# MLP of a transformer block: the remainders of the down tiles made one by one between the next group's activations

### Which function is being tuned?

```python
def first_block(x, ...):
    for l in range(DEPTH):
        ...
        h = rms_norm(x, norm_mlp_g[l]) * (1.0 + scale_f) + shift_f
        x = x + gate_f * (jnp.square(jax.nn.relu(h @ w_mlp_up[l])) @ w_mlp_down[l])
    return x
```

### What does the change do?

In `high_down` and `low_down` the splits of the four down tiles stood behind the splits of the four coefficients, and ahead of the activations of the next group. Now each of the four down tiles is split just ahead of one of the next group's four activations (ScalarE: the high part, `high_v`) and of one of its four squarings (VectorE: the remainder, `low_v`). The last group, which no activation follows, keeps its four down tiles together.

```diff
-            def high_down(g):
+            def high_coef(g):
                 act.wait_ge(v_done, g * KB + KB)
                 for j in range(G):
...
                 act.wait_ge(v_here, g * 16 + 16)
+
+            def high_v(j):
+                step(act.copy(E.v[:, HI, j], E.raw_v[:, j]))
+                act.sem_inc(v_high, 1)
+
+            def activations(g, more, beside=True):
                 for j in range(G):
-                    step(act.copy(E.v[:, HI, j], E.raw_v[:, j]))
-                    act.sem_inc(v_high, 1)
-
-            def activations(g, more):
-                for j in range(G):
+                    if beside:
+                        high_v(j)
                     act.wait_ge(u_done, g * G + (G + j + 1))
...
-            def low_down(g):
+            def low_coef(g):
...
+            def low_v(g, j):
+                dve.wait_ge(v_high, g * G + (j + 1))
+                step(dve.tensor_tensor(E.v[:, LO, j], E.raw_v[:, j], E.v[:, HI, j], ALU.subtract))
+                dve.sem_inc(v_ready, 1)
+
+            def scales(g, more, beside=None):
                 for j in range(G):
-                    dve.wait_ge(v_high, g * G + (j + 1))
-                    step(dve.tensor_tensor(E.v[:, LO, j], E.raw_v[:, j], E.v[:, HI, j], ALU.subtract))
-                    dve.sem_inc(v_ready, 1)
-
-            def scales(g, more):
-                for j in range(G):
+                    if beside is not None:
+                        low_v(beside, j)
                     dve.wait_ge(activated, g * G + (G + j + 1))
                     step(dve.tensor_tensor(E.act[:, j], E.act[:, j], E.act[:, j], ALU.mult))
...
             with dve.Fori(0, GROUPS - 2) as g:
-                low_down(g)
-                scales(g + 1, True)
+                low_coef(g)
+                scales(g + 1, True, g)
                 adds(g, True)
```

More of the change, by code:

```diff
@@ L1148, in _ @@
                 high_u(0, j)
-            activations(0, True)
+            activations(0, True, False)
             step.again()
             with act.Fori(0, GROUPS - 2) as g:
-                high_down(g)
+                high_coef(g)
                 activations(g + 1, True)
                 step.again()
-            high_down(GROUPS - 2)
+            high_coef(GROUPS - 2)
             activations(GROUPS - 1, False)
-            high_down(GROUPS - 1)
+            high_coef(GROUPS - 1)
+            for j in range(G):
+                high_v(j)
             for m in range(KB):
@@ L1210, in _ @@
             with dve.Fori(0, GROUPS - 2) as g:
-                low_down(g)
-                scales(g + 1, True)
+                low_coef(g)
+                scales(g + 1, True, g)
                 adds(g, True)
                 step.again()
-            low_down(GROUPS - 2)
-            scales(GROUPS - 1, False)
+            low_coef(GROUPS - 2)
+            scales(GROUPS - 1, False, GROUPS - 2)
             adds(GROUPS - 2)
-            low_down(GROUPS - 1)
+            low_coef(GROUPS - 1)
+            for j in range(G):
+                low_v(GROUPS - 1, j)
             adds(GROUPS - 1)
```

### Where does the old version spend its time?

One profiled execution on the slowest core, in us unless ns is written; L12 is line 12 of the kernel. 1 busy time (PEld: TensorE's weight loads), 2 busy tenths in 40 slices (PEclk: granted clock), 3 DMA queues, 4 the chain that ended last, 5 costly groups with the idle time before them and its releaser, 6 DMA issues. The chain is left out here.

```text
span 4543.0 us, 52480 instructions
## 1 busy us (share of the span) xinstructions
PE 3698.2 (81%) x17647; PEld 3060.5 (67%) x17647; DVE 2714.9 (60%) x5515; ACT 1486.5 (33%) x2569; POOL 462.3 (10%) x456
## 2 busy tenths in 40 slices
PE   0688899699858888968777887965266999999999
PEld 0566777577646677756666655655255999999998
DVE  6565424456545653346765745549995666666766
ACT  1344434322224443422222433421132333333332
POOL 0000000100000000001000210131001222222222
PEclk9899999899979999989888988987698999999999
DMA  7211122245211111224431200010057777778776
GB/s 291 75 51 35 43 75 84 104 164 172 82 57 56 46 39 62 80 80 160 144 138 37 81 32 5 24 58 32 21 143 247 286 279 269 289 253 289 268 278 211
DMA packets 259644, 583.87 MB, mean 129 GB/s; under 512 B 116080, under 2 KB 135280, under 8 KB 256880
## 3 DMA queue, kind: packets, MB, share of 16 engines
q1 hardware_dynamic: 208320, 395.09, 25.1%
q0 software_dynamic: 51120, 186.14, 12.1%
HBM read 551.55 MB, written 29.62 MB: 128 GB/s over the span
## 5 line engine op out<-in xcount | busy, mean ns | idle before, releaser
L313 PE MATMUL ps<-mix_w,mix_h 128*128 128x384 f32 (+1 forms) x2304 | 538.8, 384 | 94.3 <-DVE mix_w L726 75.0
L2809 PE MATMUL ps<-peer_h,peer_u 128*128 128x384 f32 x3072 | 561.5, 338 | 35.8 <-DVE peer_u L2907 29.4
L2809 PEld LDWEIGHTS ps<-peer_h,peer_u 128*128 128x128 f32 x3072 | 544.3, 189 | 46.1 <-DVE peer_u L2907 29.6
L313 PEld LDWEIGHTS ps<-mix_w,mix_h 128*128 128x128 f32 x2304 | 425.6, 197 | 200.5 <-DVE mix_w L726 82.8
L2820 PE MATMUL ps<-peer_v,peer_coef 128*128 128x512 f32 x2304 | 547.8, 391 | 0.0
L1084 PE MATMUL ps<-mix_h,mlp_u 128*128 128x512 f32 x1536 | 387.9, 416 | 177.5 <-DVEq L1175 177.5
L2820 PEld LDWEIGHTS ps<-peer_v,peer_coef 128*128 128x128 f32 x2304 | 430.6, 188 | 85.3
L1084 PEld LDWEIGHTS ps<-mix_h,mlp_u 128*128 128x128 f32 x1536 | 311.4, 204 | 253.0 <-DVEq L1175 185.1
L1095 PE MATMUL ps<-mlp_coef,mlp_v 128*128 128x512 f32 x1536 | 354.8, 392 | 19.5 <-DVEq L1185 19.5
L726 DVE TENSOR_TENSOR mix_w<-mix_raw,mix_w 128x1024 fp32r<-128x1024 f32 (+1 forms) x164 | 185.3, 1145 | 278.6 <-ACT mix_w L526 278.1
L1095 PEld LDWEIGHTS ps<-mlp_coef,mlp_v 128*128 128x128 f32 x1536 | 290.9, 190 | 81.1 <-DVEq L1185 20.3
(11 more groups left out here) (506 smaller groups left out, 5948.6 us busy)
## 6 DMA issues: line engine op xcount, KB each, us to landing
peer_raw_u<-in_u_tiles SPq DMA_DIRECT2D x128, 512.0 KB, 11.7
peer_raw_v<-in_v_tiles SPq DMA_DIRECT2D x128, 512.0 KB, 11.6
mlp_tiles<-in_w_ada POOLq DMA_DIRECT2D x96, 512.0 KB, 3.7
mix_raw<-in_w_rest SPq DMA_DIRECT2D x68, 512.0 KB, 3.6
mlp_raw_u<-in_w_up SPq DMA_DIRECT2D x64, 512.0 KB, 5.9
mlp_raw_v<-in_w_down SPq DMA_DIRECT2D x16, 2048.0 KB, 8.2
set_ring<-in_w_ada SPq DMA_DIRECT2D x48, 512.0 KB, 8.8
mix_raw<-in_w_a SPq DMA_DIRECT2D x48, 512.0 KB, 4.2
```

Of the source, the lines that this page charges most:

```text
L313: last = pe.matmul(proj(u, n_cols), M.H[:, x, k, b * P:(b + 1) * P], V.w[:, y, i % SLOTS_W, k % 2 * n_cols:(k % 2 + 1) * n_cols], start=k ...
L2809: last = pe.matmul(bank(M.ps, 6 + t % 2, DENSE), Q.u[:, x, t % 4, k * P:(k + 1) * P], Q.h[:, y, k, 0:DENSE], start=k + n == 0, stop=k == K ...
```

### How fast was the old version?

| what | before |
| --- | --- |
| median of 3 runs | 4538.53 us (4538.3 to 4539.97) |
| the profiled execution's own time | 4544.65 us |
| its span | 4543.0 us |
| busy over the span: PE / PE weight loads / DVE / ACT / POOL | 81% / 67% / 60% / 33% / 10% |
| 850 to 1450 us: PE busy, granted clock, DMA | 491.55 of 600 us, 0.90, 118 GB/s |
| 2000 to 2100 us: PE busy, granted clock, DMA | 62.51 of 100 us, 0.80, 165 GB/s |
| 2100 to 2440 us: PE busy, granted clock, DMA | 261.16 of 340 us, 0.87, 130 GB/s |
| up matmuls (L1084), 1536 | mean 416 ns; PE idle before them 177.5 us |
| down matmuls (L1095), 1536 | mean 392 ns; PE idle before them 19.5 us |

### What was expected?

TensorE sets the MLP pace except where it waits for VectorE. About 41 us from layer one, 25 from six layer-two gaps and about 7 from its first: together about 73 us, giving 4465 us, between 4452 and 4485.

### What happened to the run time?

The edit saved 1.7% of the run time.

The changed kernel took 4460.08 us (median of 4, 4457.59 to 4467.34) against 4539.25 us before (median of 4): a ratio of 0.9826, 95% interval 0.9809 to 0.9843. It is 79 us faster.

What follows compares the result with a forecast made beforehand.

Steps and rivals of the forecast that it cites:

- The gap of layer one: First-layer MLP: TensorE's 3.72 us idle stretch before the third up tile closes; seven gaps, slow start included, give about 41 us.
- The fourth down remainder: MLP, VectorE: the last moved down remainder ends about half a microsecond before the down matmuls need it.
- The slow matmuls: First-layer MLP: 48 up matmuls after the idle stretch, 13.5 us instead of 11.0, should return to full speed.
- the same 4.1 us: Second-layer MLP: three quarters of VectorE's 5.35 us remainder block moves behind, so the 13.16 us gap shrinks to about 9.
- two weight sums beside each addition: Second-layer MLP: VectorE does two weight sums per tile and comes late anyway, so about 9 us of gap stays.
- The collision of loads: MLP: down-tile load, issued about 9 us later, meets modulation and up loads; 7.3 MB per group at 165 GB/s, 44 us.
- The strongest way to a slower kernel: MLP: colliding loads make six groups 12 us longer each, ending near 4580 us; chance of slower 0.03.

### Why was the prediction right?

The main cause: TensorE stood idle before the third up tile of every group, until VectorE had made that tile's remainder (the raw value less its rounded high part), and three of the four down remainders that VectorE made ahead of it now come behind it. With none, one (the changed kernel), two, three and four (the kernel before) down remainders ahead of the third up tile, the idle stretch of a layer-two group was 7.67, 9.05, 10.41, 11.78 and 13.16 us: 1.37 us for each, which is one remainder's 1.23 us and the step to the next. In layer one it was nothing, nothing, 0.97, 2.34 and 3.72 us, and the kernel took 4458.1, 4460.08, 4485.15, 4514.1 and 4539.25 us. The Trainium skill, page "PSUM — Partial Sum Buffer", section "Engine vs sequencer instructions", states that the queues of ScalarE and VectorE are strictly first in, first out. The trace agrees: in the kernel before, the four down remainders ran from 1095.83 to 1101.18 us, and the squaring (1101.42) and the up remainder that TensorE waited for (1102.33) came behind them.

- **The gap of layer one closes.** The forecast was that the up remainder ends just before TensorE needs it, by 0.4 us; measured: 0.35 us. The fourth down remainder was to end half a microsecond before the down matmuls need it, and ended 0.56 us before. The idle stretch, 3.5 to 4.1 us in seven groups, is gone, a group lasts 43.52 us in place of 49.0 to 50.1, and the stage became 43.8 us shorter where 41 were forecast.
- **The slow matmuls go with it.** The forecast put 2 to 2.5 us on them in each group whose gap closes. The busy time of all up matmuls fell by 20.2 us, about 2.5 us in each of eight such groups. In the kernel before, the granted clock over the 5.4 us behind the 3.72 us stop was 0.50, that is 1.2 GHz; in the changed kernel TensorE doesn't stop, and it is 1.00, or 2.4 GHz:

Stretches of the kernel before (columns: stretch, us, busy time and instructions of PE, PEld, DVE, ACT and POOL, granted clock, DMA share, GB/s):

```profile
1103.67:1109.10 5.43, 5.43 (x13) 4.27 (x14) 1.92 (x2) 0.00 (x0) 0.00 (x0) 0.50 0.92 383
1109.10:1117.19 8.09, 8.09 (x37) 6.68 (x36) 1.92 (x2) 1.65 (x2) 0.00 (x0) 1.00 0.33 112
```

A stretch of the changed kernel, from where TensorE reaches the third up tile:

```profile
1113.20:1118.70 5.50, 5.50 (x26) 4.55 (x25) 4.17 (x4) 2.71 (x3) 0.00 (x0) 1.00 0.00 0
```

  In 5.4 us 13 matmuls began before, and 26 in 5.5 us after. The loads of the first row (383 GB/s) are not needed for it: with three down tiles split ahead, the clock behind a stop of 2.34 us was 0.69 over 5.5 us with no load moving. The Trainium skill, page "TensorE: Matmul & The Clock Gate", section "What's actually happening", says that the clock is set by how busy the engine has been and that the default is the slow level, which activity releases; the rows agree, 0.50 behind a stop and 1.00 without one.
- **Layer two gains the same 4.1 us and keeps the rest.** Forecast: 13.16 to about 9 us, slow matmuls staying, 32 us in all with the first, short gap. Measured: 9.05 us, slow matmuls in each of these groups (a granted clock of 0.65 over the 5.5 us behind one of them), 32.0 us. The reason given, two weight sums beside each addition, was right: with the second sum left out the idle stretch vanished, the stage took 364.6 us in place of 429.3, and the kernel 4396.21 us.
- **The collision of loads did not come.** The load of the next down tiles is issued later, as forecast: just ahead of the down matmuls (1080.22 us in one group, where TensorE starts them at 1080.57), together with four up tiles. The strongest way to a slower kernel took 165 GB/s as what the loads would get, 44 us for a group's loads, and came to 4580 us. That rate was a mean over 100 us, of which the first 27 loaded nothing and whose slices of 2.5 us reached 474 GB/s. The sum doesn't come out either: the 44 us less the 26 that it had left are 18 us a group, and why it counts 12 it does not say; a group loads 8.39 MB and not 7.3; and its 4580 us leave out the 41 us that layer one was to gain. The DMA view of the changed kernel from 1070 to 1120 us, with its 40 slices of 1.25 us:

```profile
GB/s 0 0 0 0 0 0 0 0 79 210 354 419 433 344 410 419 419 419 400 374 364 347 69 242 151 239 180 167 252 131 282 7 0 0 0 0 0 0 0 0
DMA packets 1872, 8.39 MB, mean 168 GB/s; under 512 B 208, under 2 KB 208, under 8 KB 1744
...
mlp_tiles<-in_w_ada POOLq DMA_DIRECT2D x8, 512.0 KB, 3.9
mlp_raw_v<-in_w_down SPq DMA_DIRECT2D x1, 2048.0 KB, 8.0
mlp_raw_u<-in_w_up SPq DMA_DIRECT2D x4, 512.0 KB, 9.6
```

  The burst moved at 344 to 433 GB/s and was over by 1097.5 us, ahead of the next group's first split of a down tile at 1105.80. The down tiles landed in 8.0 us. The up tiles took longer than before (median over the kernel 9.2 us, against 5.9), but ScalarE waited for an up tile four times in all, as before (11.8 us, against 11.4).
- **What was not separated.** The forecast spoke of VectorE alone and did not work out what ScalarE's part of the change gives. With VectorE's new order and ScalarE's four casts left in one block the kernel took 4475.24 us, and 14.3 of the 75.8 us in the MLP stages were lost again, so the gap of layer one closes only with both: once VectorE's list is short, the activation behind the four casts is the next to be late, by 0.55 us in a group of layer one (2.70 and 2.97 us in the first group of each layer).

### What carries over to other kernels?

When an engine waits for one product of another, list what stands ahead of that product in the other's order and move what is needed later behind it; the wait shrinks by the durations moved, until it is gone. Do it on every engine that feeds the product, and check the new deadline of what was moved: here the last down remainder still made it by 0.56 us. A stop on TensorE is priced with the slow matmuls behind it, which were a quarter of this gain.

### What was not expected of the hardware?

How slowly TensorE starts again depended on the length of the stop, but not in proportion to it. Behind stops of 0.38 to 1.45 us the next 48 matmuls took 11.2 us (11.0 without a stop), and the granted clock behind stops of 0.55, 0.97 and 1.45 us was 1.00; a stop cost about 0.3 us beside its own length (groups of 44.37 and 44.78 us with stops of 0.55 and 0.97 us, against 43.52). Behind stops of 2.12 to 2.97 us it was 0.69 over the next 5.5 us, the 48 matmuls took 12.8 us, and a group with a stop of 2.34 us took 1.9 us more than the stop itself. Behind the stops of about 13.2 us in the kernel before they took 12.5 to 14.0 us. No run here has a stop between 1.45 and 2.12 us at the up matmuls.

So splitting a third down tile ahead cost 34.3 us in the MLP stages, of which 14.5 us are busy time of the up matmuls, where the second had cost 20.6 us, of which 3.7 are.

Loads in two queues reached 433 GB/s in a slice of 1.25 us. The trace of the kernel before already had a slice of 459 GB/s, so the rate could have been read ahead of the change.
